# Splitting the 512-column product of each weight tile into two of 256 columns that share one accumulator, and reading the output tiles straight from PSUM

**Profile.** The page is one execution under the profiler, slowest core; times in us unless marked ns, Lnnn a source line. Parts: engine busy times, 40 slices in busy tenths (PEclk is TensorE's granted clock), DMA queues, the critical chain, the costliest instruction groups (busy, mean ns, idle before and its releaser), DMA issues. The chain is left out here.

```text
span 4704.6 us, 73595 instructions
## 1 busy us (share of the span) xinstructions
PE 4111.4 (87%) x21772; PEld 3385.0 (72%) x21772; DVE 3198.7 (68%) x5725; ACT 2375.7 (50%) x4099; POOL 153.6 (3%) x63
## 2 busy tenths in 40 slices
PE   5887996857899999878977999817999999999998
PEld 3445884446788888765566887716888888888887
DVE  7777644567777666669967655698666666666667
ACT  4665543024455555442244444418777777555554
POOL 3000000000000000004301000000000000000000
PEclk9998997988899999989988999859999999999999
DMA  6884532003455555440024553401655555555554
GB/s 242 300 303 164 161 105 67 0 0 128 151 189 188 191 188 187 143 150 1 1 81 158 168 183 116 138 0 46 191 187 191 187 187 188 190 189 187 189 190 162
DMA packets 199626, 704.20 MB, mean 150 GB/s; under 512 B 29655, under 2 KB 29688, under 8 KB 198776
## 3 DMA queue, kind: packets, MB, share of 16 engines
q1 hardware_dynamic: 199096, 698.43, 45.3%
q0 software_dynamic: 448, 4.80, 0.2%
HBM read 701.05 MB, written 2.10 MB: 149 GB/s over the span
## 5 line engine op out<-in xcount | busy, mean ns | idle before, releaser
L201 DVE TENSOR_TENSOR weights_lo<-ring,weights_hi 128x512 fp32r<-128x512 f32 x2624 | 1782.9, 701 | 975.6 <-ACT weights_hi L194 964.5
L194 ACT ACTIVATE weights_hi<-ring 128x512 fp32r<-128x512 f32 x2624 | 1611.8, 630 | 1401.0 <-PE ps L659 1194.9
L659 PE MATMUL ps<-expert_parts,weights_hi 128*128 128x512 f32 x4224 | 1455.7, 393 | 11.2 <-DVE expert_parts L621 7.4
L659 PE MATMUL ps<-expert_parts,weights_lo 128*128 128x256 f32 x4224 | 1140.4, 280 | 0.0
L659 PEld LDWEIGHTS ps<-expert_parts,weights_hi 128*128 128x128 f32 x4224 | 777.2, 188 | 170.7 <-issue 8.4
L659 PEld LDWEIGHTS ps<-expert_parts,weights_lo 128*128 128x128 f32 x4224 | 796.0, 188 | 21.9
L659 PE MATMUL ps<-mlp_parts,weights_hi 128*128 128x512 f32 x1024 | 353.6, 394 | 16.0 <-PEq L440 16.0
L659 PE MATMUL ps<-hidden,weights_hi 128*128 128x512 f32 x1024 | 351.2, 392 | 0.0
L659 PE MATMUL ps<-att_parts,weights_hi 128*128 128x512 f32 x768 | 270.5, 400 | 30.5 <-DVE att_parts L621 28.9
L405 PE MATMUL ps<-weights_hi,silu_parts 128*128 128x512 f32 x384 | 196.2, 511 | 97.3 <-DVE weights_lo L201 96.2
L659 PE MATMUL ps<-mlp_parts,weights_lo 128*128 128x256 f32 x1024 | 276.9, 281 | 0.0
(11 more groups left out here) (444 smaller groups left out, 5525.5 us busy)
## 6 DMA issues: line engine op xcount, KB each, us to landing
ring<-in_w_mlp SPq DMA_DIRECT2D x256, 512.0 KB, 3.3
ring<-in_w_u SPq DMA_DIRECT2D x256, 512.0 KB, 3.5
ring<-in_w_v_tab SPq DMA_DIRECT2D x256, 512.0 KB, 3.4
ring<-in_w_ada SPq DMA_DIRECT2D x192, 512.0 KB, 4.6
ring<-in_w_mix SPq DMA_DIRECT2D x88, 512.0 KB, 3.3
ring<-in_w_out SPq DMA_DIRECT2D x64, 512.0 KB, 3.4
ring<-in_w_in SPq DMA_DIRECT2D x48, 512.0 KB, 3.3
ring<-in_w_q SPq DMA_DIRECT2D x32, 512.0 KB, 3.2
```

The costliest lines, as they stand in the source:

```text
L194: act.activation(core.hi[:, g % SLOTS], core.ring[:, slot, at:at + QUARTER], ACT.Copy).then_inc(core.rounded, 1)
L201: dve.tensor_tensor(core.lo[:, g % SLOTS], core.ring[:, slot, at:at + QUARTER], core.hi[:, g % SLOTS].bitcast(F32), ALU.subtract).then_inc ...
L659: mm = pe.matmul(out, part[:, g % SLOTS, k, :], moving, start=at == 0 and part is core.hi, stop=last and part is core.hi)
```

**Starting point.**

- time, median of 3: 4705.09 us
- profiled execution's span: 4704.6 us
- TensorE matmul busy: 4111.4 us (87%), 21772 matmuls
- TensorE weight load busy: 3385.0 us (72%), 21772 loads
- VectorE busy: 3198.7 us (68%)
- ScalarE busy: 2375.7 us (50%)
- mean DMA rate: 150 GB/s
- mean granted TensorE clock: 0.942
- k steps of the projections at L659 (512-column matmuls of all stages): 8896

**Reference program.**

```python
mod = (silu(c) @ w_ada + b_ada)                    # one row
hl = rmsnorm(x) * (1 + sc1) + sh1
u = centred_dwconv(hl @ w_in[:, :HY_PROJ], ...)    # 3-tap convolution on the projection
xbc = silu(centred_dwconv(h @ w_in[:, o0:o1], ...))  # for x and for the context
x = x + g1 * (concat([y_hy, y_ssd]) @ w_out)
x = x + g2 * (square(relu(hl2 @ w_mlp1)) @ w_mlp2)
# second block
proj = rms_norm(h) @ w_in                          # 3072 columns
z = z * sigmoid(z @ glu_w)
h = h + y @ w_out
h = h + (softmax(q @ k.T) @ v) @ w_o               # q, k, v: projections too
act = gelu(h @ u_tab.T)                            # 16384 experts of width 2048
h = h + (gates * act) @ v_tab
```

**Change tried.** The three products of a k step become three matmuls of 256 columns, all into the same 256 columns of a bank, so a finished bank holds the finished tile. ScalarE's copy and VectorE's add of the halves are gone. A layer is now read either by ScalarE (its activation or copy reads PSUM and counts `taken_act`) or by VectorE (its add to the stream reads PSUM and counts `taken_dve`). In the convolution layers ScalarE reads the bank twice. The squared ReLU is now a ReLU on ScalarE and a square on VectorE. Where a stage goes from a layer of one reader to one of the other, the first round of tiles on TensorE is written out ahead of the loop, because its waits are on the other count. The number of slots for the shaped tile is that of the unroll (2, or 4 for the one layer of 8 k steps).

```diff
@@ products, on TensorE @@
-                for part in ((core.lo, core.hi) if last else (core.hi, core.lo)):
-                    for j, r in enumerate(layer.rhs):
-                        if part is core.hi:
-                            out, moving = ps[:, s % 2 + 2 * j, :], r[:, at].rearrange("p a t -> p (a t)")
-                        else:
-                            out, moving = ps[:, s % 2 + 2 * j, 0:T], r[:, at, 0, :]
-                        mm = pe.matmul(out, part[:, g % SLOTS, k, :], moving,
-                                       start=at == 0 and part is core.hi, stop=last and part is core.hi)
+                for part, half in ((core.hi, 0), (core.hi, 1), (core.lo, 0)):
+                    for out, r in zip(banks(layer, s), layer.rhs):
+                        mm = pe.matmul(out, part[:, g % SLOTS, k, :], r[:, at, half, :],
+                                       start=at == 0 and part is core.hi and half == 0, stop=last and part is core.lo)
@@ take, on ScalarE @@
-                    for j, slot in enumerate(slots(layer, n, s)):
-                        ins = act.activation(slot, ps[:, s % 2 + 2 * j, T:2 * T], ACT.Copy)
-                    ins.then_inc(core.moved, 1)
-                    if layer.shape is not None:
-                        act.wait_ge(core.summed, i * layer.unroll + (layer.N + s + 3))
-                        layer.shape(act, n, slots(layer, n, s)).then_inc(core.shaped, 1)
+                    if layer.by_act:
+                        act.wait_ge(core.multiplied, i * layer.per + (layer.Q + SLOTS + (s + 1) * layer.quarters))
+                        if layer.into is not None:
+                            ins = act.activation(layer.into(n), banks(layer, s)[0], ACT.Copy)
+                        else:
+                            ins = layer.shape(act, n, slots(layer, s), banks(layer, s))
+                        ins.then_inc(core.taken_act, 1)
@@ take, on VectorE @@
-                    dve.wait_ge(core.moved, i * layer.unroll + (layer.M + s + 1))
-                    for j, slot in enumerate(slots(layer, n, s)):
-                        ins = dve.tensor_tensor(slot, slot, ps[:, s % 2 + 2 * j, 0:T], ALU.add)
-                    ins.then_inc(core.summed, 1)
...
+                    done = i * layer.unroll + (layer.N + s + 3)
+                    if not layer.by_act:
+                        def read(ins):
+                            ins.then_inc(core.taken_dve, 1)
+                            dve.wait_ge(core.taken_dve, done)
+
+                        dve.wait_ge(core.multiplied, i * layer.per + (layer.Q + SLOTS + (s + 1) * layer.quarters))
+                        layer.finish(dve, n, slots(layer, s)[0], banks(layer, s)[0], read)
                     elif layer.finish is not None:
-                        dve.wait_ge(core.summed, i * layer.unroll + (layer.N + s + 3))
...
+                        dve.wait_ge(core.taken_act, done)
+                        layer.finish(dve, n, slots(layer, s))
@@ the stream's add @@
-        ins = dve.tensor_tensor(core.x[:, n, :], core.x[:, n, :], slots[0], ALU.add)
+        read(dve.tensor_tensor(core.x[:, n, :], core.x[:, n, :], bank, ALU.add))
```

More of the change, by code:

```diff
@@ L145, in __init__ @@
         self.rounded, self.split, self.multiplied = (self.sem(f"weights_{n}") for n in ("rounded", "split", "multiplied"))
-        self.moved, self.summed, self.shaped = (self.sem(f"tile_{n}") for n in ("moved", "summed", "shaped"))
+        self.taken_act, self.taken_dve = self.sem("tile_taken_by_scalar"), self.sem("tile_taken_by_vector")
+        self.rounded_parts = self.sem("parts_rounded")
         self.source_rounded, self.source_split = self.sem("source_rounded"), self.sem("source_split")
-        self.quarters, self.tiles, self.moves, self.shapes, self.sources = 0, 0, 0, 0, 0
+        self.quarters, self.act_tiles, self.dve_tiles, self.groups, self.sources = 0, 0, 0, 0, 0
         self.begun = False
@@ L373, in _ @@
             dve.sem_inc(core.multiplied, SLOTS)
-            dve.sem_inc(core.summed, 2)
+            dve.sem_inc(core.taken_act, 2)
+            dve.sem_inc(core.taken_dve, 2)
             dve.memset(core.ones[:], 1.0)
@@ L385, in take @@
                 dve.wait_ge(core.multiplied, i * (2 * KD) + (SLOTS + (s + 1) * KD))
-                dve.tensor_copy(rows[:, s], ps[0:4, s, :]).then_inc(core.summed, 1)
+                dve.tensor_copy(rows[:, s], ps[0:4, s, :]).then_inc(core.taken_dve, 1)
             begin(core, dve, make_lo, 2 * KD, 0, False)
@@ L409, in turn @@
             def turn(i, b):
-                pe.wait_ge(core.summed, i * 2 + (b + 3))
+                pe.wait_ge(core.taken_dve, i * 2 + (b + 3))
                 for j in range(BANK // P):
@@ L431, in start_stage @@
     core.quarters += blocks * KD
-    core.tiles += blocks
+    core.dve_tiles += blocks
     core.begun = True
@@ L438, in split_stage @@
     nc, group = core.nc, 4
-    base = core.shapes
+    base = core.groups
     with nc.Block() as block:
@@ L443, in _ @@
             for t in range(0, tiles, group):
-                act.activation(dst[:, t:t + group, 0, :], src[:, t:t + group, :], ACT.Copy).then_inc(core.shaped, 1)
+                act.activation(dst[:, t:t + group, 0, :], src[:, t:t + group, :], ACT.Copy).then_inc(core.rounded_parts, 1)
         @block.vector
@@ L448, in _ @@
             for t in range(0, tiles, group):
-                dve.wait_ge(core.shaped, base + t // group + 1)
+                dve.wait_ge(core.rounded_parts, base + t // group + 1)
                 dve.tensor_tensor(dst[:, t:t + group, 1, :], src[:, t:t + group, :],
                                   dst[:, t:t + group, 0, :].bitcast(F32), ALU.subtract)
-    core.shapes += tiles // group
+    core.groups += tiles // group
 class Norm:
@@ L501, in linear_stage @@
     for layer in layers:
-        layer.Q, layer.N, layer.M, layer.S, layer.A = core.quarters, core.tiles, core.moves, core.shapes, core.sources
+        layer.by_act = layer.into is not None or layer.shape is not None
+        layer.taken = core.taken_act if layer.by_act else core.taken_dve
+        layer.Q, layer.N, layer.A = core.quarters, core.act_tiles if layer.by_act else core.dve_tiles, core.sources
         core.quarters += layer.tiles * layer.quarters
-        core.tiles += layer.tiles
-        core.moves += layer.tiles
-        core.shapes += layer.tiles if layer.shape is not None else 0
+        core.act_tiles += layer.tiles if layer.by_act else 0
+        core.dve_tiles += 0 if layer.by_act else layer.tiles
         core.sources += layer.quarters if layer.source is not None else 0
@@ L510, in linear_stage @@
         width = max([len(layer.rhs) for layer in layers if layer.into is None], default=0)
-        sums = own.enter_context(nc.sbuf_tensor(f"{name}_sums", [P, 2, width, T], F32)) if width else None
+        sums = own.enter_context(nc.sbuf_tensor(f"{name}_sums", [P, max(layer.unroll for layer in layers), width, T], F32)) if width else None
         if norm is not None:
@@ L514, in linear_stage, with slots, banks @@
         block = own.enter_context(nc.Block())
[L516 to L519, removed]
+        def slots(layer, s):
+            return [sums[:, s, j, :] for j in range(len(layer.rhs))]
+        def banks(layer, s):
+            return [ps[:, s % 2 + 2 * j, 0:T] for j in range(len(layer.rhs))]
         def run(eng, make, source_of, take_of):
@@ L580, in take @@
                 def take(act, n, i, s):
-                    act.wait_ge(core.multiplied, i * layer.per + (layer.Q + SLOTS + (s + 1) * layer.quarters))
-                    for j, slot in enumerate(slots(layer, n, s)):
-                        ins = act.activation(slot, ps[:, s % 2 + 2 * j, T:2 * T], ACT.Copy)
-                    ins.then_inc(core.moved, 1)
-                    if layer.shape is not None:
-                        act.wait_ge(core.summed, i * layer.unroll + (layer.N + s + 3))
-                        layer.shape(act, n, slots(layer, n, s)).then_inc(core.shaped, 1)
+                    if layer.by_act:
[5 more added lines that the diff above has]
+                        ins.then_inc(core.taken_act, 1)
                 return take
@@ L630, in take @@
                         core.dve.loop(i, layer.steps * layer.unroll, chained)
-                    dve.wait_ge(core.moved, i * layer.unroll + (layer.M + s + 1))
-                    for j, slot in enumerate(slots(layer, n, s)):
-                        ins = dve.tensor_tensor(slot, slot, ps[:, s % 2 + 2 * j, 0:T], ALU.add)
-                    ins.then_inc(core.summed, 1)
-                    if layer.shape is not None:
-                        dve.wait_ge(core.shaped, i * layer.unroll + (layer.S + s + 1))
+                    done = i * layer.unroll + (layer.N + s + 3)
[5 more added lines that the diff above has]
+                        layer.finish(dve, n, slots(layer, s)[0], banks(layer, s)[0], read)
                     elif layer.finish is not None:
```

(74 more changed lines are left out.)

**After the run.** The edit cost 0.97% of the run time.

The changed kernel takes 4752.93 us, the median of four runs (4742.97 to 4763.2), against 4705.91 us (4704.88 to 4707.2) before: ratio 1.0097, 95% interval [1.008, 1.0113], so slower by 1.0%. A ratio in this document is an estimate with its own interval, and not the quotient of the two medians beside it. The spread is new as well: 20 us, where four runs of the kernel before spread over 2 and two later sets of nine over 6 and 7.

A forecast was written before the change was run, and what follows sets the result against it. The prediction took TensorE to bound the kernel where the change acts: 4705 us, +40 us for slower k steps, -10 us at the stage ends, sum 4735 us, 8 times in 10 between 4700 and 4790 us.

The forecast's parts named there:

- TensorE bounds the projections: In the experts' projections TensorE lacks work for 0.5 of 800 us; removing copy (367 ns) and add (414 ns) brings nothing inside.
- Three matmuls of 256 columns take 3 to 6 ns more than one of 512 and one of 256.: In each projection k step, three short matmuls make 0.351 to 0.354 us against 0.348 us.
- a small fixed cost of one more matmul: The explanation given for the 3 to 6 ns more in each k step, taken as 4.5 ns.
- the step: The pace of the projections' matmuls: 4.5 ns more for each of 8896 k steps, +40 us.
- The stage ends give back about 1 us each, 10 us in all.: At eleven projection stage ends, copy and add no longer precede the last tile's use: about 1 us each, -10 us.
- The sum.: Whole kernel: 4705 + 40 - 10 = 4735 us; slower by over 0.2% was given 0.63.
- The other way: Two weights_hi matmuls take exactly half the 512-column step each, k step stays 0.348 us: 4695 us; faster by over 0.2%: 0.13.
- The slow side: A fixed cost of 12 ns a matmul makes the k step 0.36 us: about 4800 us; no separate chance given.

**Why the prediction was right in size, and where its terms were off.**

The prediction said: slower, 4735 us, between 4700 and 4790. Measured were 4752.93 us, +1.0%. All four times (4742.97 to 4763.2) lie above the forecast and inside the range. The main cause of the slowdown is the split of the wide product: each of the 8896 k steps now has one more matmul, with its own weight load, for the same 768 columns. Made alone in the kernel before, the split cost 55 us. Whether the matmul or the load costs was not separated.

- **TensorE bounds the projections, so the removed copy and add bring nothing inside them.** Right. With the new readout and the old pair of matmuls TensorE made 3457 matmuls in 600 us of the experts' projection, as many as before, though a copy of 367 ns and an add of 414 ns a tile were gone from the other engines. The matmul's busy time says nothing of the pace: it is 600 us in every one of these stretches, with 347.1 or 355.9 ns a k step. The Trainium skill, page Perfetto Trace Analysis, section "Identifying the Most-Contended Engine", says that the matmul's busy share is not a good measure of how close a kernel is to its roofline, and takes the share of the peak arithmetic rate and the weight load's busy share instead. This trace agrees on the matmul's share. The weight load's went from 527 to 600 of 600 us with the third load, in a kernel that became slower, and it is 600 at both 117.3 and 118.6 ns a matmul, so for the pace the counts decide.
- **Three matmuls of 256 columns take 3 to 6 ns more than one of 512 and one of 256.** Right in size for the fast rhythm, except where a weight tile serves two inputs. In the experts' first projection 600 us hold 3457 matmuls before (347.1 ns a k step) and 5116 after (351.8 ns): +4.7 ns, where 4.5 was predicted. The prediction had read its steps from starts rounded to 10 ns, so that it came within 0.2 ns is in part luck. That it is the split and not the readout was shown from both sides: with the wide product split alone and the old readout kept, the kernel took 4763.75 us, 55 us more than before; with the readout alone changed it took 4691.03 us, 15 us less; with the split in every other k step it took 4725.79 us, 17 us more, and the k step grew by 2.7 ns on average. Neither the shared accumulator (the split into separate halves cost as much) nor two loads of the same weights in succession (with the order turned to hi, lo, hi the changed kernel took 4759.77 us, within the spread of its other times) is the reason. The Trainium skill, page TensorE: Matmul & The Clock Gate, section "Back-to-back issue gap", gives isolated matmuls a fixed 2.5 ns each on top of their columns at 2.4 GHz. The sign agrees with this trace, but in the long streams here the added matmul cost 4.7 ns, and a step of 256 columns took 117.3 ns where an estimate by that page's formula is 109; the measurement decides.
- **That this is "a small fixed cost of one more matmul".** Not borne out step by step. In the first stage 192 weight tiles each multiply two inputs; these 384 k steps took 135.4 us before and 135.2 us after, with 384 matmuls more. And with the split in every other k step, the k steps that were split and those that were not took 350.0 ns each, where they take 352.0 and 347.3 ns in streams of one kind. So 4.7 ns is what the whole stream's pace changes by in the stages of one input, and what makes it so stays open.
- **What the step missed: a stream of equal 256-column matmuls does not have one pace.** The prediction multiplied one pace by all k steps. The traces show three, 117.3, 118.6 and 120.0 ns a matmul, at a granted clock of 1.00: 5116, 5058 or 5002 matmuls in 600 us. In the changed kernel's first trace the MLP ran at 118.6 ns and so cost 17.2 us for 2048 k steps (8.4 ns each); in its second trace, with the same code, it ran at 117.3 ns. That lifts the time above the fast pace's. It is also large enough for the spread of 20 us, where sets of the kernel before spread over 2 to 7: with the order turned to hi, lo, hi, one execution ran the experts' stage at 120.0 ns and took 1476.0 us for it, against 1447.1 us at mostly 117.3. That the rhythms make the spread is argued from this and not shown, as the two traced executions of the changed kernel differ by only 1.6 us. What picks the rhythm was not tried; within the experts' stage of that first trace it changed only where a chunk of the second projection began and held in between.
- **The stage ends give back about 1 us each, 10 us in all.** Right in sign, with the wrong content. The six short gaps behind a projection stage (10 to 27 us, up to the next projection or the end of the kernel) took 98.4 us before and 94.8 us after: 0.6 us each. Outside the projection stages the changed kernel is 15.3 us shorter all the same. Of these, 6.4 us lie between the memory keys' projection and the attention's output projection (138.3 to 131.9 us), and 4.9 us between the projection for the experts' choice and the experts (222.6 to 217.7 us). In both TensorE had the higher clock for longer in the changed kernel.

Stretches of the kernel before, then of the changed one: all of the first gap, and the key scores that open the second; the granted clock is the number behind POOL's.

```profile
2751.80:2890.10 138.30, 128.03 (x531) 102.28 (x529) 67.77 (x128) 53.33 (x99) 0.00 (x0) 0.95 0.37 122
3042.00:3050.00 8.00, 8.00 (x47) 8.00 (x45) 0.00 (x0) 3.07 (x3) 0.00 (x0) 0.50 0.00 0
```

```profile
2779.50:2911.40 131.90, 121.79 (x532) 97.85 (x530) 67.33 (x127) 53.31 (x99) 0.00 (x0) 1.00 0.39 128
3062.20:3068.50 6.30, 6.30 (x64) 6.12 (x64) 0.00 (x0) 3.07 (x3) 0.00 (x0) 1.00 0.01 3
```

Nearly all of these 11.3 us go with the clock and not with the readout. The split alone and the split in every other k step, both with the old readout, also took 218.3 us for the second gap, and the kernels with the new one 217.6 to 217.8. In the first gap the split in every other k step (old readout) took 136.5 us and the changed kernel with its products in the order hi, lo, hi (new readout) 136.2 us, both at a mean granted clock of 0.96, where the trace of the kernel before has 138.3 us at 0.95 and that of the changed kernel 131.9 us at 1.00. Timed by itself, with the old pair of matmuls, the new readout was worth 15 us. By its trace 2.7 of these lie in the six short gaps (98.4 to 95.7 us), 3.2 and 4.9 in the two long ones, and 3.6 ahead of the first projection, so the stage ends are the smaller part, and how much the readout has to do with the rest stays open.

- **The sum.** +40 and -10 us were predicted; in the profiled execution it was +51.9 in the projection stages and -15.3 elsewhere. The term that was too small is the pace, because of the slow rhythm: 8896 k steps x 4.7 ns are 42 us, and the MLP alone, at 118.6 ns a matmul, brought 17.2 us where 2048 x 4.7 ns are 9.6 us. The larger gain elsewhere, mostly the clock's, hid a part of that; it was no part of the sum. The other way, that the two halves follow each other at half of the old 512-column step and the kernel ends at 4695 us, did not come in the long stages: by the starts in the experts' projection the wide product took 229.7 ns, and two halves take 2 x 117.3 = 234.6 ns or more. It did come in the 384 k steps with two inputs, where the wide product took 234.1 ns. The slow side, 0.36 us a k step, was reached as well, in the one experts' stage at 120.0 ns a matmul.

**What to carry to other kernels.**

Where TensorE is the bound, count its matmuls as well as its columns: a split that keeps the columns but adds a matmul was paid here with 4.7 ns on 347 in the stages of one input, while the copy and add that it saves on other engines brought nothing inside the projections. Measure this in the stream that the kernel has: where each weight tile served two inputs, the same split cost nothing. Read the pace from counts in a long stretch without waits, and read several such stretches, since a stream of equal short matmuls can run at more than one pace. Here the kernel took 15 us less with the readout straight from PSUM alone and 55 us more with the split alone.

**What the runs showed of the hardware.**

- At a granted clock of 1.00 (2.4 GHz), an unbroken stream of 256-column matmuls, each with a 128x128 weight load, ran at one of three paces: 117.3, 118.6 or 120.0 ns. The starts in the trace put the levels at 117.33, 118.67 and 120.0 ns, equal distances of 1.33 ns. Each held for hundreds of microseconds somewhere (700 us and more), some stretches for only the 90 us of one chunk, and executions of the same program drew them differently. The mixed streams of one input showed one pace: 512 and 256 in turn in both stretches of the kernel before and with the readout alone changed (3457 or 3458 matmuls), and the split in every other k step (4287 and 4288).
- In a stream, a step's length depends on what surrounds it. A 512-column matmul took 229.7 ns to the next start in the kernel before, 233.3 ns where every other k step was split, and 234.1 ns on average in the part of the first stage with two inputs, all at a granted clock of 1.00.
- A part of the times off the projections goes with the clock and not with the work. The 64 matmuls of the experts' key scores, first in the kernel before, then in the changed one, with start and duration in us:

```profile
3039.81 10.57 PE L1808 MATMUL ps<-peer_keys,peer_q 64*128 64x128 f32 x64 [1.20 <-PEq L509]
```

```profile
3062.15 6.36 PE L1822 MATMUL ps<-peer_keys,peer_q 64*128 64x128 f32 x64 [0.73 <-PEq L512]
```

The same instructions took 10.57 us and 6.36 us. Within them the granted clock was 0.50 (1.2 GHz) in the kernel before and 1.00 (2.4 GHz) in the changed one, though both came out of a projection at 1.00. TensorE had been without work for 1.20 us ahead of them in the one and for 0.73 us in the other, but that is not what decides: the split alone, with the old readout, has the same 1.20 us ahead of them and takes 6.36 us.

```profile
3070.29 6.36 PE L1806 MATMUL ps<-peer_keys,peer_q 64*128 64x128 f32 x64 [1.20 <-PEq L509]
```
